# A decoder block with 32 experts on one core: early team flag, split first gates, and up and down matrices fetched in pieces

**Profile.** How to read it: one execution, slowest core, us unless ns; L and a number is a source line. 1 busy time by engine, 2 the same in 40 slices (tenths; PEclk the granted TensorE clock), 3 DMA queues, 4 the chain that set the end, 5 groups by cost and what they waited for, 6 DMA issues and landing times.

```text
span 781.2 us, 10671 instructions
## 1 busy us (share of the span) xinstructions
PE 592.6 (76%) x4273; PEld 399.0 (51%) x4273; DVE 244.0 (31%) x410; ACT 183.0 (23%) x249; POOL 10.9 (1%) x26
## 2 busy tenths in 40 slices
PE   3999999999999999997682583583582592593595
PEld 2999999989899999762220220220220220220231
DVE  5786685846454456661010010010010000000001
ACT  5354553544425444350000000000000000000002
POOL 3000000000000000000000000000000000000000
PEclk9999999999999999999697696695796697696699
DMA  8768659564537766989999999999999999999995
GB/s 238 231 159 270 181 169 283 190 200 151 185 121 214 248 212 220 347 327 384 429 429 429 426 429 430 428 426 431 427 429 430 427 427 430 429 426 430 428 418 191
DMA packets 87258, 255.36 MB, mean 327 GB/s; under 512 B 8384, under 2 KB 57536, under 8 KB 74176
## 3 DMA queue, kind: packets, MB, share of 16 engines
q1 hardware_dynamic: 84864, 254.83, 84.7%
q10 hardware_dynamic: 2368, 0.17, 0.2%
HBM read 253.93 MB, written 1.05 MB: 326 GB/s over the span
## 4 chain that ended last, share of the span: by engine, by line
PE 58%; DMA 34%; DVE 4%; SPq 2%; ACT 1%; issue 1%; DVEq 0%; POOLq 0%; POOL 0%; ACTq 0%
PE ps L1158 57%; DMA ring<-in_w_down 31%; DMA gain<-in_g_mix 1%; SPq L494 1%; DMA ring<-in_w_out 1%; DMA ring<-in_w_attn 1%; ACT work L644 1%; DVE split L770 1%; DVE hn L790 1%; SPq L522 0%; DVE low_part L767 0%; PE ps L1240 0%; DVE hT L798 0%; ACT high_part L598 0%; DVE bias_t L819 0%
## 5 line engine op out<-in xcount | busy, mean ns | idle before, releaser
L1158 PE MATMUL ps<-store,work 128*32 128x512 f32 x128 | 87.8, 848 | 158.3 <-DMA ring<-in_w_down 111.1
L1158 PE MATMUL ps<-ring,work 128*32 128x512 f32 x840 | 162.2, 615 | 0.0
L1158 PEld LDWEIGHTS ps<-store,work 128*32 128x32 f32 x128 | 17.3, 148 | 220.6 <-DMA ring<-in_w_down 120.4
L1158 PE MATMUL ps<-hT,split 128*128 128x256 f32 x768 | 93.8, 284 | 2.9 <-DVE hT L798 1.8
L1158 PEld LDWEIGHTS ps<-hT,split 128*128 128x128 f32 x768 | 92.6, 192 | 4.3 <-issue 2.9
L770 DVE TENSOR_TENSOR split<-ring,split 128x768 fp32r<-128x768 f32 (+1 forms) x72 | 73.4, 1044 | 52.0 <-ACT split L598 51.7
L1158 PE MATMUL ps<-hT_slot,work 128*32 128x512 f32 x128 | 87.8, 848 | 0.0
L1158 PE MATMUL ps<-oRT_slot,work 128*32 128x512 f32 x128 | 87.8, 847 | 0.0
L1074 DVE TENSOR_TENSOR work<-ps,gain_s 128x512 f32<-128x512 f32 x16 | 11.1, 692 | 244.0 <-PE ps L1158 244.0
L598 ACT ACTIVATE split<-ring 128x768 fp32r<-128x768 f32 (+1 forms) x72 | 64.9, 916 | 79.5 <-PE ps L1158 54.8
L1158 PE MATMUL ps<-split,hT 128*128 128x384 f32 (+1 forms) x384 | 80.5, 365 | 0.0
(11 more groups left out here) (193 smaller groups left out, 729.5 us busy)
## 6 DMA issues: line engine op xcount, KB each, us to landing
ring<-in_w_gate SPq DMA_DIRECT2D x18, 2048.0 KB, 28.1
ring<-in_w_up SPq DMA_DIRECT2D x16, 2048.0 KB, 40.8
ring<-in_w_in SPq DMA_DIRECT2D x80, 256.0 KB, 3.0
ring<-in_w_in SPq DMA_DIRECT2D x96, 192.0 KB, 4.0
mid<-in_w_up SPq DMA_DIRECT2D x8, 2048.0 KB, 35.9
store<-in_w_down SPq DMA_DIRECT2D x7, 2048.0 KB, 19.8
ring<-in_w_up SPq DMA_DIRECT2D x14, 1024.0 KB, 23.5
hT_slot<-in_w_down SPq DMA_DIRECT2D x6, 2048.0 KB, 24.3
```

The source lines that it names most:

```text
L1158: return pe.matmul(o, lhsT=l, rhs=r, start=start, stop=stop, skip_group_check=shared)
```

**Starting point.**

- median of three runs: 781.7 us
- the profiled execution: 782.9 us, span 781.2 us
- TensorE products busy: 592.6 us (76%)
- VectorE, ScalarE busy: 244.0 us (31%), 183.0 us (23%)
- read from HBM: 253.93 MB
- mean rate over the span: 326 GB/s
- granted TensorE clock, mean: 0.89

**Task.**

```python
h = rms_norm(x, g_mix)
proj = h @ w_in                       # 1024 x 9728: attention q/k/v, retention q/k/v/gate, two branch gates
A = dilated window attention of 3 head groups, merged by their softmax denominators     # 256 x 512
R = silu(g) * group_norm(chunkwise retention)                                          # 256 x 1024
x = x + (sigmoid(gA) * (A @ w_attn) + sigmoid(gR) * (R @ w_ret)) @ w_out
h2 = rms_norm(x, g_ffn)
# top-1 of 4 groups, then top-2 of the 8 experts inside it; weight = p(group) * softmax over the two
for e in range(32):
    y += gate[:, e] * ((silu(h2 @ w_gate[e]) * (h2 @ w_up[e])) @ w_down[e])             # 1024x512, 1024x512, 512x1024
x = rms_norm(x + y, g_final)
```

**Patch.** It does five things.

1. VectorE writes `first_team` from the count of team 0's fullest expert, as the first thing after it: 1 where it is at most 32, 0 otherwise. SyncE waits for that flag and calls the first refill with it, ahead of its waits for the table.
2. On TensorE the gather of pass 0 is cut: steps 0 to 3; steps 4 and 5; then gate steps 0 to 3, after the eviction of the first half; gather steps 6 and 7; the opening sum and the schedule's products; and the other gate steps after the second half's eviction. A wait for `early` is moved ahead of the first gates.
3. The second down matrix's quarters come after chunks 0 and 2 of the two `w_ret` quads. Two quarters of the first down matrix come behind the two quads, into the place of `oAT`.
4. Two quarters of the first up matrix come after chunks 1 and 3 of the first `w_out` quad, behind a wait for the attention branch's sums (`bA_ev`), into the place of its gates. Its second half comes after `b_ready`.
5. The second and third up matrices come in quarters, each after one chunk of the last quad is used, and the first half of the first down matrix after `x2_ev`. Counts of the semaphores follow.

```diff
-            def load_quad(Q, piece, after_use=False, behind=None, between=None):
+            def load_quad(Q, piece, after_use=False, fill=None):
                 for s in range(CH):
-                    if s == 2 and between is not None:
-                        quarter(*between)
...
-                    if behind is not None:
-                        quarter(behind[0], behind[1][:, bass.ds(s * 1024, 1024)], s)
+                    if fill is not None and fill[2][s] is not None:
+                        i = fill[2][s]
+                        quarter(fill[0], fill[1][:, bass.ds(i * 1024, 1024)], i)
...
-            sp.sem_inc(up_loaded, 32)
             first_home(1)
             load_quad(Q_ATTN, full_rows(wattn_v, 0), after_use=True)
-            for m, (Q, view, c) in enumerate(((Q_WRET, wret_v, 0), (Q_WRET + 1, wret_v, CH),
-                                              (Q_OUT, wout_v, 0), (Q_OUT + 1, wout_v, CH))):
-                load_quad(Q, full_rows(view, c), after_use=True, behind=(D_AT[2], wd_v[2]) if m == 3 else None,
-                          between=(D_AT[1], wd_v[1][:, bass.ds(m * 1024, 1024)], m))
+            load_quad(Q_WRET, full_rows(wret_v, 0), after_use=True, fill=(D_AT[1], wd_v[1], (0, None, 1, None)))
+            quarter(D_AT[0], wd_v[0][:, bass.ds(2048, 1024)], 2)
+            load_quad(Q_WRET + 1, full_rows(wret_v, CH), after_use=True, fill=(D_AT[1], wd_v[1], (2, None, 3, None)))
+            quarter(D_AT[0], wd_v[0][:, bass.ds(3072, 1024)], 3)
+            sp.wait_ge(bA_ev, KT // 2)
+            load_quad(Q_OUT, full_rows(wout_v, 0), after_use=True, fill=(U_AT[0], wu_v[0], (None, 0, None, 1)))
+            load_quad(Q_OUT + 1, full_rows(wout_v, CH), after_use=True, fill=(D_AT[2], wd_v[2], (0, 1, 2, 3)))
...
             sp.wait_ge(b_ready, len(MERGED))
-            load_whole(0, wu_v, U_AT, (0,), up_loaded)
-            sp.wait_ge(chunk_used, CH * QUADS)
-            load_whole(0, wu_v, U_AT, (1, 2), up_loaded)
+            sp.dma_start(slots[U_AT[0]][:, 2048:4096], wu_v[0][:, 2048:4096]).then_inc(up_loaded, 16)
+            for s in range(CH):
+                sp.wait_ge(chunk_used, CH * (Q_OUT + 1) + s + 1)
+                words = slice(s * RAW, (s + 1) * RAW)
+                for j in (1, 2):
+                    sp.dma_start(slots[U_AT[j]][:, words], wu_v[j][:, words]).then_inc(up_loaded, 16)
             sp.wait_ge(x2_ev, 2 * TT)
-            load_whole(0, wd_v, D_AT, (0,), down_loaded)
+            sp.dma_start(slots[D_AT[0]][:, 0:2048], wd_v[0][:, 0:2048]).then_inc(down_loaded, 16)
...
+            sp.wait_ge(first_ready, 1)
+            refill(0, sp.value_load(first_team[0:1, 0:1], min_val=0, max_val=1), 0, first=True)
             sp.wait_ge(sched_ready, 2)
             sp.wait_ge(order_ready, 1)
...
-            refill(0, team_of(1), 0, first=True)
...
             link(dve.tensor_reduce(fuller[:, :], ps[0:NP, 2, 0:TEAM], AX_X, ALU.max))
+            dve.tensor_scalar(first_team[:, :], fuller[0:1, :], float(SLOTS), None, ALU.is_le).then_inc(first_ready, 1)
+            dve.wait_ge(first_ready, 1)
...
+                gather(range(4)).then_inc(gather_lo, 1)
                 if first:
+                    gather((4, 5))
+                    pe.wait_ge(early, 16 * (TEAM * PAIRS + GI + 4 + CH + 6))
+                    pe.wait_ge(gate_loaded, 64)
+                    pe.wait_ge(xg_ev, 1)
+                    for k in (0, 2):
+                        team(2, w_gate, range(k, k + 2), xg, slice(0, FF), KT).then_inc(gate_part, 1)
+                    gather((6, 7)).then_inc(gather_hi, 1)
                     begin_sum(1, 1)
                     pe.wait_ge(rounds_ready, 1)
...
+                    pe.wait_ge(xg_ev, 2)
```

More of the change, by code:

```diff
@@ L240, in hybrid_block @@
         last_pass = sb("last_pass", [1, 1], I32)
+        first_team = sb("first_team", [1, 1], I32)
         started = work[0:1, 3072:3072 + PASSES * NP].rearrange("p (n q) -> p n q", q=NP)
@@ L258, in hybrid_block @@
         order_chain, order_ready = sem("order_chain"), sem("order_ready")
+        first_ready = sem("first_ready")
         s_out = sem("s_out")
@@ L1403, in one_pass, with gather @@
                     pe.wait_ge(pgt_ev, n)
[L1404 to L1409, removed]
-                if first:
+                def gather(steps):
+                    for k in steps:
+                        for t in range(TT):
+                            ins = mm(ps[:, k // 4, (k % 4) * P:(k % 4 + 1) * P], hn[:, t, k, :], onehot[:, t, :],
+                                     t == 0, t == TT - 1)
+                    return ins
+                gather(range(4)).then_inc(gather_lo, 1)
+                if first:
+                    gather((4, 5))
[5 more added lines that the diff above has]
+                    gather((6, 7)).then_inc(gather_hi, 1)
                     begin_sum(1, 1)
@@ L1415, in one_pass @@
                     mm(ps[0:1, 3, NP:2 * NP], rounds[:, :], before[0:NP, 0:NP], True, True).then_inc(sched_psum, 1)
-                    pe.wait_ge(early, 16 * (TEAM * PAIRS + GI + 4 + CH + 2))
+                    pe.wait_ge(xg_ev, 2)
                 else:
+                    gather(range(4, KT)).then_inc(gather_hi, 1)
                     pe.wait_ge(yS_ev[0], n)
                     scatter(0, 0)
[L1420 to L1424, removed]
+                    pe.wait_ge(xg_ev, 2 * n + 2)
+                    pe.wait_ge(gate_loaded, 64 * n + 192)
                 team(2, w_gate, range(4 if first else 0, KT), xg, slice(0, FF), KT).then_inc(gate_done, 1)
@@ L1433, in one_pass @@
                     scatter(1, 1)
-                pe.wait_ge(up_loaded, 80 * n + 80)
+                pe.wait_ge(up_loaded, 80 * n + 144)
                 for h, done in enumerate((up_half, up_done)):
```

**Outcome.** New time over old: 0.9956, so close to no change.

The changed kernel took 779.14 us (median of six, 777.94 to 779.80) against 781.84 us for the kernel before in the same session: ratio 0.9956, 95% interval 0.9938 to 0.9974. Timed again in five rounds it was 778.18 against 782.21 us: ratio 0.9953, 0.9935 to 0.9970. So it is faster by some 0.45%, 2 to 5 us, and which side of half a percent it lies on stays open. The forecast was 777.7. Both medians lie in the whole range of the prediction (776.4 to 781.9), but only the second lies in the forecast's own range (776.7 to 778.8); the first lies beside the third rival's 779.2.

A forecast was written before the change was run, and what follows sets the result against it. From about 350 us the kernel was taken as one long queue of transfers. Gates issued 3.2 us earlier plus 0.8 us for the projection's stall gave 4.0 us off 781.7: 777.7, range 776.4 to 781.9, forecast's own 776.7 to 778.8.

The forecast's parts named there:

- third rival: First pass's fetches: small pieces at 288 GB/s end at 347 and the gates start behind them; gain 2.5, time 779.2; 14%.
- the rule that the queue's start moves the end: From about 350 us: the end moves by as much as the transfer queue starts earlier or is shorter at its start.
- second rival: Expert stage: engines run dry later at a point TensorE sets, so the gain is only 0.6 us, time 781.1; 10%.
- The flag and the split gates: Second pass's first gate issue: at 347.15 instead of 350.34, 3.2 us earlier from both parts together.
- the flag's 0.2 us: VectorE's routing chain: the flag instruction and its semaphore wait delay the first gather's eviction by 0.2 us, paid in full.
- TensorE's later instants: First pass's gates: end at 353.9, about as today; engines still have work when the third part comes; no cost.
- Clearing the queue: Ahead of the second pass's gates: first pass's transfers end at 340 instead of 348; without it about 1 us lost.
- The projection's stall: Last output quad's third chunk: one quarter ahead instead of two saves 0.8 us of idle TensorE, bounds 0 and 0.9.
- The retention quads: Two retention quads: three quarters each instead of one, costed at 0 on 2.1 us of slack at the third chunk.
- a sign of being wrong: Retention and output stages: TensorE idle in front of chunks between 284 and 307 us would show the prediction wrong.
- The first rival: Retention quads: six chunks come late, 1.3 us of stall each, 7.8 us lost, time 785.5; 10%.
- The small pieces: First pass's fetches: 7.2 MB in small pieces at 341 GB/s would end at 343, and the sum would hold.

The follow-up runs named there:

- e2: Kernel before with the early team flag and the gates split between the gathers, on the old fetch order; ratio 0.9975.
- e8: Changed kernel with each weight chunk of the last five quads as two transfers of 64 partitions with 4 KB rows; 792.8 us, ratio 1.0138.
- e9: Changed kernel with the first down matrix fetched whole after the projection and the first gates after a quarter of the gather; 777.9 us, ratio 0.9930.
- e5: Changed kernel with the first four gate pieces waiting for the second pair of gate steps; ratio 0.9986.
- e7: Changed kernel with the first gates one step earlier, after a quarter of the gather is evicted; 777.1 us, ratio 0.9939.
- e10: Changed kernel with the third opening sum moved behind the first gates; 779.61 us, ratio 0.9960.
- e11: As e9, and with the third opening sum moved behind the first gates; 778.08 us, ratio 0.9936.
- e1: Kernel before with the early team flag alone, old fetch order and gates after the whole gather; ratio 0.9997.
- e4: Changed kernel without the flag, so SyncE waits for the table; split gates and new fetch order stay; 785.2 us, ratio 1.0045.

**Why the prediction came out as it did.**

**The bound, and the rule that the queue's start moves the end.** Right, and the rest column is the evidence: 430.9 before, 430.7 after, and between 429.4 and 431.4 over issues that differ by 8.5 us. (The strip's flat part goes to 431 and not to the 434 that the prediction read.) The second rival (the head start is not handed on) is out.

**The flag and the split gates.** 3.2 us forecast; the head went from 8.35 to 5.21, 3.14 us, at the same clock. The gather's 2.94 and the gates' 0.43 us cadence came as worked out. The first eviction on VectorE in the trace after started at 343.70, 2.25 us after the gather's start against 2.09 before, so the flag's 0.2 us was paid:

```profile
341.50 0.14 DVE L1096 TENSOR_SCALAR first_team<-fuller 1x1 int32<-1x1 f32 x1
...
343.70 0.68 DVE L1081 TENSOR_TENSOR work<-ps,gain_s 128x512 f32<-128x512 f32 x1
```

TensorE's later instants stood as forecast: the third part went at 354.0, some 6 us after the first pieces began to flow, and the queue still had work (share 1.01 from 352 to 360).

**The fetch order's two effects.** Clearing the queue: forecast at about 1 us if missing; e2's rest is 0.7 to 1.3 us longer, one trace inside a spread as wide. The projection's stall: 0.8 forecast, 0.99 measured between 23.82 and 22.83, with the third chunk's idle time gone. In the second trace it was 0.33 only.

**The retention quads: the step that failed.** I costed the added quarters at 0, on 2.1 us of slack at the third chunk against 1.2 to 1.8 for a quarter ahead, and took "the chunks beside it" to be alike. They are not: behind the fourth chunk of the first retention quad stand VectorE's four evictions, and the room there was 1.2 us. The new order puts a quarter right ahead of just that chunk. The trace after has 0.78 us more over these quads, and 0.3 to 0.9 us stand in five of ten traces with the new or partly new order (e8, whose chunks are cut otherwise, left aside). The chunk issued at 284.24 was used at 290.11, 5.9 us, 1.7 more than before; less the 1.2 of room, that leaves some 0.5 us, the idle TensorE before 296.01, which the prediction had listed as a sign of being wrong. The quarter of 282.22 stood ahead; the one issued right behind, at 285.10, is not needed for it, as e9 shows. The first rival named late chunks and priced them ten times too high. With it the traces close: 3.14 (head) + 0.99 - 0.78 = 3.35, and 0.33 from TensorE reaching the `w_attn` quad earlier (272.46 against 272.79), together the 3.68 between the two issues. The last 0.33 is luck: no transfer and no product ahead of that instant was changed, and the instant wanders by 2 us from trace to trace. The change's own terms come to 3.35, not 4.0.

**The small pieces.** The third rival's conditions did not come. At the same distance behind the first issue the pieces flowed at 347 GB/s (348.32 to 356.32) against 332 before, and the first pass's bytes had landed by 341, not 347. That the first median, 779.14, met its 779.2 says nothing for it. Nor do its terms give that figure: 3.2 and 0.4 less 0.6 is a gain of 3.0 us, 778.7, where the prediction wrote 2.5.

**From the trace to the median.** 4.0 us came off 781.7 as if a median execution had no other source of spread. The profiled executions gained 3.7 and 4.1 (spans), the medians 2.7 and 4.0 and, by the ratios, 3.4 and 3.7. I had not counted on a stage whose length depends on the granted clock, 10.04 or 12.3 us, nor on the first product of the `w_attn` quad lying anywhere in 2.2 us. What share of executions of each kernel falls into the half clock is open. The mean clock of every execution is on record, but 6 us at half clock move it by only 0.004 (estimated as half of 6 in 780 us), and it spreads by more. Of fourteen traces five were at half clock somewhere between the projection and the first gates: e5, e7 and e10 lost over 1 us by it, e8 0.8 and e11 0.1. The one edit tried did not keep the clock up, though in e11 the routing stage no longer paid for it.

Also open is why e1's timing shows less than its trace.

**What to carry to other kernels.**

In a kernel that is one long queue of transfers, find the first transfer of the saturated stretch, follow what its issue waits for, and measure everything by that instant: here, in the traces, what it gained or lost came back at the end to within the 2 us of spread, and bytes moved ahead of an idle stretch came back hardly at all. A wait on a full table can often be replaced by a wait on the one bit of it that the next step needs, and the reordering which that allows may be a loss without it, as e4 shows. Before pieces are put between latency-bound chunks on a shared queue, find the slack of each chunk and not of one: the one that counts here had 1.2 us and not 2.1, since another engine had other work just behind it.

**What the runs showed of the hardware.**

The granted clock fell from 2.4 to 1.2 GHz in the routing stage in some executions (e5, e7) and not in others of kernels whose code there is the same. TensorE had been doing transposes and products of 36 columns; three opening sums then took 5.47 us instead of 2.82.

Two transfers of 64 partitions with rows of 4 KB kept the engines at a share of 1.04 for 259 GB/s, where two of 128 partitions with rows of 2 KB, the same bytes, left them at 0.86 for 293 GB/s in the kernel after; the kernel became over 10 us slower than before the change. Their issue on SyncE was slower as well, at a median of 542 ns against 386.

From one guest issue to the next it is 58.4 to 58.7 us in most passes (the first left aside), but in every trace one or two take 59.7 to 60.4 us, not always the same ones (578.53 to 638.60 before, 515.97 to 575.80 after). I did not find the cause.
